# Value products of two neighbouring heads issued alternately in the two column halves, in the first block's mixers

**Trace summary.** One profiled execution on the slowest core, in us unless ns is written; L12 is line 12 of the kernel. 1 busy time (PEld: TensorE's weight loads), 2 busy tenths in 40 slices (PEclk: granted clock), 3 DMA queues, 4 the chain that ended last, 5 costly groups with the idle time before them and its releaser, 6 DMA issues.

```text
span 2787.5 us, 29502 instructions
## 1 busy us (share of the span) xinstructions
PE 2608.7 (94%) x12430; PEld 1938.4 (70%) x12430; DVE 1216.1 (44%) x1682; ACT 832.7 (30%) x1168; POOL 453.2 (16%) x352
## 2 busy tenths in 40 slices
PE   8999999999999999999999999999989799877874
PEld 6888887657888888888887658888866558432221
DVE  4333346534553445535356425543434654431114
ACT  4222332254322233223332354222223432210012
POOL 3201230003210233202210003211212112000001
PEclk9999999999999999999999999999999999989897
DMA  4232252102332333333232102433231200469992
GB/s 160 83 111 94 74 210 76 61 1 76 136 134 93 125 102 121 129 134 130 76 106 76 46 1 77 159 128 121 98 113 49 84 1 4 167 273 422 422 419 108
DMA packets 56217, 348.38 MB, mean 125 GB/s; under 512 B 6258, under 2 KB 6258, under 8 KB 19602
## 3 DMA queue, kind: packets, MB, share of 16 engines
q1 hardware_dynamic: 48690, 317.66, 30.4%
q0 software_dynamic: 4944, 20.40, 2.0%
q10 hardware_dynamic: 2448, 8.39, 0.7%
HBM read 329.65 MB, written 16.78 MB: 124 GB/s over the span
## 4 chain that ended last, share of the span: by engine, by line
PE 88%; DVE 5%; DMA 3%; issue 2%; ACT 2%; POOL 1%; POOLq 0%; SPq 0%; DVEq 0%; ACTq 0%
PE psum L200 87%; DMA expert_ring<-moe_in 1%; PE psum L203 1%; DMA expert_ring<-moe_down 1%; DVE mixer_arena L230 1%; DVE x L230 1%; ACT mixer_arena L218 1%; DVE small L239 0%; POOL square_sum L222 0%; DVE mixer_arena L222 0%; ACT mixer_arena L219 0%; DVE w_lo L222 0%; DVE square_sum L222 0%; DVE experts_arena L227 0%; ACT w_hi L219 0%
## 5 line engine op out<-in xcount | busy, mean ns | idle before, releaser
L200 PE MATMUL psum<-h_hi,w_hi 128*128 128x512 f32 x1904 | 754.1, 396 | 11.1 <-ACT h_hi L219 9.5
L222 DVE TENSOR_TENSOR w_lo<-ring,w_hi 128x1024 fp32r<-128x1024 f32 x358 | 462.1, 1301 | 651.9 <-ACT w_hi L219 651.4
L200 PE MATMUL psum<-h_lo,w_hi 128*128 128x512 f32 x1904 | 744.9, 391 | 1.5 <-DVE w_lo L222 0.8
L200 PE MATMUL psum<-h_hi,w_lo 128*128 128x512 f32 x1904 | 744.1, 391 | 0.0
L219 ACT ACTIVATE w_hi<-ring 128x1024 fp32r<-128x1024 f32 x358 | 370.5, 1039 | 762.5 <-PE psum L200 700.5
L200 PEld LDWEIGHTS psum<-h_hi,w_hi 128*128 128x128 f32 x1904 | 359.5, 189 | 94.2 <-issue 17.3
L200 PEld LDWEIGHTS psum<-h_lo,w_hi 128*128 128x128 f32 x1904 | 359.6, 189 | 82.1 <-issue 4.9
L200 PEld LDWEIGHTS psum<-h_hi,w_lo 128*128 128x128 f32 x1904 | 359.3, 189 | 75.1
L200 PE MATMUL psum<-hidden_hi,w_lo 128*128 128x512 f32 x704 | 273.9, 389 | 0.0
L200 PE MATMUL psum<-hidden_hi,w_hi 128*128 128x512 f32 x704 | 273.9, 389 | 0.0
L200 PE MATMUL psum<-hidden_lo,w_hi 128*128 128x512 f32 x704 | 273.9, 389 | 0.0
(11 more groups left out here) (197 smaller groups left out, 2062.4 us busy)
## 6 DMA issues: line engine op xcount, KB each, us to landing
ring<-ffn_in SPq DMA_DIRECT2D x88, 1024.0 KB, 5.6
expert_ring<-moe_in SPq DMA_DIRECT2D x64, 1024.0 KB, 23.7
ring<-ffn_out SPq DMA_DIRECT2D x32, 1024.0 KB, 4.9
expert_ring<-moe_down SPq DMA_DIRECT2D x32, 1024.0 KB, 25.6
ring<-w_mod SPq DMA_DIRECT2D x24, 1024.0 KB, 4.9
ring<-mix_w_in SPq DMA_DIRECT2D x20, 1024.0 KB, 4.9
ring<-ffn_out SPq DMA_DIRECT2D x16, 512.0 KB, 4.3
ring<-mix_w_out SPq DMA_DIRECT2D x8, 1024.0 KB, 4.9
```

Source lines behind the costliest of these rows:

```text
L200: return self.e.matmul(out, lhsT, rhs, start=start, stop=stop, skip_group_check=loose) if self.e else UNBUILT
L222: return self.e.tensor_tensor(out, a, b, op) if self.e else UNBUILT
```

**Timings so far.**

| | us |
|---|---|
| median of 3 runs | 2793.21 |
| lowest to highest | 2792.24 to 2796.97 |
| the profiled execution, its time | 2789.36 |
| its span in the trace | 2787.5 |
| TensorE busy | 2608.7 (94%) |
| VectorE busy | 1216.1 (44%) |
| ScalarE busy | 832.7 (30%) |
| GpSimd busy | 453.2 (16%) |

**Reference program.**

```python
def stick_breaking(q, k, v):
    def block(args):
        z = jnp.einsum("bqhd,bkhd->bhqk", qi, k) * scale
        log_beta = jax.nn.log_sigmoid(z)
        log_not = jnp.where(mask, jax.nn.log_sigmoid(-z), 0.0)
        remain = lax.cumsum(log_not, axis=3, reverse=True) - log_not
        w = jnp.where(mask, jnp.exp(log_beta + remain), 0.0)
        return jnp.einsum("bhqk,bkhd->bqhd", w.astype(v.dtype), v)
...
def hybrid_mixer(h, ...):
    y_conv = conv_module(u_conv, conv_w, conv_b, conv_ln_g, conv_ln_b)
    y_sb = stick_breaking(sb(q_sb), sb(k_sb), sb(v_sb)).reshape(B, S, D_SB)
    y_r = retention(rotary(rt(q_r), pos), rotary(rt(k_r), pos), rt(v_r))
    y_r = jax.nn.silu(g_r.astype(jnp.float32)) * head_norm(y_r, ret_norm_g)
    return jnp.concatenate([y_conv, y_sb, y_r.astype(h.dtype)], axis=-1) @ w_out
```

**Change tried.** The value products of heads 2p and 2p+1 are computed by one function call: for each of the four key tiles, the matmul of the one head (columns 0 to 63) is followed by that of the other (columns 64 to 127). A pair starts when both heads' weights are there, signals once for both, and its bank is claimed for both readers. The calls move accordingly: retention's pairs go behind the third product of queries and keys, and behind the first stick-breaking scores, ahead of the value projection; stick-breaking's pairs go ahead of the mix (the sums over later keys) of every second head, and the last pair into the output projection. ScalarE and VectorE read the two results one behind the other, and ScalarE's order of weight splits and retention copies is adapted.

```diff
--- before.py
+++ after.py
@@ -863,10 +863,11 @@
             m.then_inc(*turned.inc((L, half)))
         for j in range(4):
             product(e, KD, *h, QK_BANKS[j], ("qk", L, j), lambda n: (projected.at((L, Q_SB + 2 * j + n)),))
-            if j:
-                ret_mix_tensor(e, L, j - 1)
+            if j == 2:
+                ret_mix_tensor(e, L, 0)
             ret_scores_tensor(e, L, j)
         sb_scores_tensor(e, L, 0)
+        ret_mix_tensor(e, L, 2)
         for t in range(NT):
             claim(e, V_BANKS[t], projected.at((L, V_SB + t)))
         k0 = 0
@@ -884,14 +885,13 @@
                               w_lo[:, b, c], k0 + k == 0, k0 + k == KD - 1, (), ())
             k0 += kn
             m.then_inc(*products.inc(("sub", s), *[("v", L)] * (k0 == KD)))
-        ret_mix_tensor(e, L, RET_HEADS - 1)
 
         for i in range(SB_HEADS):
             if i + 1 < SB_HEADS:
                 sb_scores_tensor(e, L, i + 1)
+            if i and i % 2 == 0:
+                sb_out_tensor(e, L, i - 2)
             sb_mix_tensor(e, L, i)
-            if i:
-                sb_out_tensor(e, L, i - 1)
             if i in (0, 3):
                 ret_centre_tensor(e, L, i // 3)
             elif i in (1, 5):
@@ -937,7 +937,7 @@
             for k in range(4, KD - 1):
                 part(n, k)
             if n == 0:
-                sb_out_tensor(e, L, SB_HEADS - 1)
+                sb_out_tensor(e, L, SB_HEADS - 2)
         for n in range(2):
             part(n, KD - 1).then_inc(*products.inc((("mix_out", L, 0), n), *[("sub", subs[1])] * n))
 
@@ -977,15 +977,17 @@
                 m.then_inc(*suffixed.inc((L, i, kt)))
 
     def sb_out_tensor(e, L, i):
-        rows, w = rows_of(i), soft(L, 3 + i % 2)
-        claim(e, SB_OUT, y_lo_v.at((L, Y_SB + i // 2, i % 2)))
-        e.wait_ge(*sb_weight.at((L, i, 2)))
+
+        claim(e, SB_OUT, *(y_lo_v.at((L, Y_SB + i // 2, p)) for p in range(2)))
+        for h in (i, i + 1):
+            e.wait_ge(*sb_weight.at((L, h, 2)))
         for kt in range(NT):
             off, n = SB_PART[kt][0], T - kt * P
             e.wait_ge(*projected.at((L, V_SB + kt)))
-            m = e.matmul(psum[rows, SB_OUT, kt * P:T], mix_tile(L, V_SB + kt)[:, i * HEAD:(i + 1) * HEAD], w[:, off:off + n],
-                         kt == 0, kt == NT - 1)
-        m.then_inc(*sb_mixed.inc((L, i)))
+            for h in (i, i + 1):
+                m = e.matmul(psum[rows_of(h), SB_OUT, kt * P:T], mix_tile(L, V_SB + kt)[:, h * HEAD:(h + 1) * HEAD],
+                             soft(L, 3 + h % 2)[:, off:off + n], kt == 0, kt == NT - 1)
+        m.then_inc(*sb_mixed.inc((L, i), (L, i + 1)))
 
     def ret_scores_tensor(e, L, i):
         rows = rows_of(i)
@@ -1001,15 +1003,17 @@
         m.then_inc(*ret_scored.inc((L, i)))
 
     def ret_mix_tensor(e, L, i):
-        rows, s = rows_of(i), soft(L, 1 + i % 2)
-        claim(e, SPARE, ret_copied.at((L, i)))
+
+        claim(e, SPARE, *(ret_copied.at((L, h)) for h in (i, i + 1)))
         for kt in range(NT):
             n, c = T - kt * P, SB_PART[kt][0]
             e.wait_ge(*v_turned.at((L, kt // 2)))
-            e.wait_ge(*ret_decayed.at((L, i, kt)))
-            at = V_R * T + kt * CW + i * HEAD
-            m = e.matmul(psum[rows, SPARE, kt * P:T], mix_mem[L][0][:, at:at + HEAD], s[:, c:c + n], kt == 0, kt == NT - 1)
-        m.then_inc(*ret_mixed.inc((L, i)))
+            for h in (i, i + 1):
+                e.wait_ge(*ret_decayed.at((L, h, kt)))
+                at = V_R * T + kt * CW + h * HEAD
+                m = e.matmul(psum[rows_of(h), SPARE, kt * P:T], mix_mem[L][0][:, at:at + HEAD], soft(L, 1 + h % 2)[:, c:c + n],
+                             kt == 0, kt == NT - 1)
+        m.then_inc(*ret_mixed.inc((L, i), (L, i + 1)))
 
     def ret_centre_tensor(e, L, n):
         claim(e, SPARE, ret_centred.at((L, n)))
@@ -1085,7 +1089,8 @@
         for i in range(SB_HEADS):
             if i + 1 < SB_HEADS:
                 sb_scores_vector(e, L, i + 1)
-            if i:
+            if i and i % 2 == 0:
+                sb_out_vector(e, L, i - 2)
                 sb_out_vector(e, L, i - 1)
             conv(5)
             if i in (0, 3):
@@ -1107,7 +1112,8 @@
                                            ALU.mult).then_inc(*conv_normed.inc())
                     e.wait_ge(*conv_normed.now())
                     e.tensor_scalar(a, a, W("conv_ln_b", at, at + 1), None, ALU.add).then_inc(*conv_normed.inc((L, n)))
-        sb_out_vector(e, L, SB_HEADS - 1)
+        for i in (SB_HEADS - 2, SB_HEADS - 1):
+            sb_out_vector(e, L, i)
         for j in range(D // CW):
             split_lo(e, 2)
             for n in range(2):
@@ -1212,12 +1218,15 @@
             e.wait_ge(*turned.at((L, half)))
             e.activation(mix_tile(L, V_R + half), psum[:, TURN_BANKS[half], :], ACT.Copy).then_inc(*v_turned.inc((L, half)))
         split_hi(e, 2)
-        for i in range(3):
-            split_hi(e, 2)
+        split_hi(e, 4)
+        for i in range(2):
             ret_copy_scalar(e, L, i)
+        split_hi(e, 2)
         sb_scores_scalar(e, L, 0)
-        split_hi(e, 4)
-        ret_copy_scalar(e, L, 3)
+        split_hi(e, 2)
+        for i in (2, 3):
+            ret_copy_scalar(e, L, i)
+        split_hi(e, 2)
         for i in range(SB_HEADS):
             if i + 1 < SB_HEADS:
                 sb_scores_scalar(e, L, i + 1)
@@ -1227,7 +1236,8 @@
             for bi, (a, b) in enumerate(SB_SPANS):
                 e.wait_ge(*suffixed.at((L, i, 0 if bi == 0 else SB_ORDER[-1])))
                 e.activation(w[:, a:b], psum[:, SB_BANKS[i % 2][bi], 0:b - a], ACT.Exp).then_inc(*sb_weight.inc((L, i, bi)))
-            if i:
+            if i and i % 2 == 0:
+                sb_out_scalar(e, L, i - 2)
                 sb_out_scalar(e, L, i - 1)
             if i in (0, 3):
                 n = i // 3
@@ -1259,7 +1269,8 @@
                 for n in range(2):
                     e.wait_ge(*conv_silu.at((L, n)))
                     e.activation(y_high(L, Y_CONV + n), mix_tile(L, ACC + n), ACT.Copy).then_inc(*y_hi.inc((L, Y_CONV + n, 0)))
-        sb_out_scalar(e, L, SB_HEADS - 1)
+        for i in (SB_HEADS - 2, SB_HEADS - 1):
+            sb_out_scalar(e, L, i)
         for j in range(D // CW):
             split_hi(e, 2)
             for n in range(2):
```

**Forecast.** TensorE was taken as the bound (busy 187.66 of 190 us where the change acts). Per block 13.8 - 2.3 - 3.8 - 1.0 = 6.7 us, 13.4 in all: from 2793.2 to about 2780 us, 2770 to 2786 in 8 of 10 cases.

**Outcome.** Change in run time: -0.17%.

| | us |
|---|---|
| before, median of 20 runs | 2793.36 (2790.84 to 2797.69) |
| changed, median of 20 runs | 2789.09 (2785.44 to 2792.87) |
| ratio | 0.9983, 95% interval 0.9976 to 0.9990 |
| span of the profiled executions, before and changed | 2787.5 and 2786.5 |

The kernel became faster by 4.3 us, or 0.17%. The forecast was 13.4 us, and its range ended at 2786. A gain under 0.2% had been given a chance of 0.04.

A forecast was written before the change was run, and what follows sets the result against it.

The forecast's parts named there:

- 27.6 us of value products removed: In both mixers: six value products of 2.3 us go, 13.8 us a block, 27.6 us in both.
- A pair of heads' value products costs what one head's costs: Value products on TensorE: 16 alternating matmuls for two heads take 2.37 us, about one head's 2.3 us.
- the rival that the alternating matmuls would not overlap: Value products: nothing is removed, lost cover and later copies stay, about 2800 us; chance of slower 0.03.
- VectorE's scaling of the values loses the product that covered it, 2.3 us: Behind the value projection: TensorE's wait grows from 2.05 to about 4.4 us, 2.3 us back a block.
- What that wait does besides: Behind the value projection: only the wait of about 4.4 us was counted, with no term for matmuls behind it.
- Scores wait a little more, about 1 us with the last copies: Scores closer behind the mix wait some 0.3 us three times; two copies precede the last product: 1 us a block.
- The output projection gives 3.8 us back: End of each block: projection starts 4.7 us sooner after mix 6, GpSimd's low parts only 0.9 us sooner: 3.8 us back.
- GpSimd's chain: Ahead of the output projection: weights, two copies of 0.6 us, normalisation, gates; ends only about 0.9 us sooner.

**Why the prediction fell short.**

The forecast was 13.4 us less, from 2793.2 to 2780 us: 27.6 us of value products removed, minus what waits and later copies give back. The direction was right and the size was not: 4.3 us. The main cause is TensorE's granted clock, a term that the sum did not have. The forecast priced the waits that grow and took every matmul behind them at full speed (2.4 GHz). The change makes TensorE wait longer behind the value projection, for VectorE to scale the values, and several times in a row at the output projection. Behind both the clock falls to half (1.2 GHz) for some microseconds, and by the profiled executions this gives back about 9.6 us more than the forecast allowed. Over the timed executions the mean granted clock fell from 0.9672 to 0.9631. One minus the clock, times the span, is what the half clock costs if TensorE never idles: it grew by 11.2 us, while the rest of the span became 16.0 us shorter. Filling the wait behind the value projection with matmuls whose results nobody reads, with nothing removed, took the changed kernel from 2789.1 to 2776.2 us. The same filling made the kernel before 8.9 us faster, so a part of that loss was there already.

Point by point, for one block:

- **A pair of heads' value products costs what one head's costs.** Right. Sixteen alternating matmuls take 2.37 us, eight of one head took 2.37. The Trainium skill describes this in "TensorE: Matmul & The Clock Gate", section "Part 3: Packing small matmuls — row/col tiling": matmuls on different parts of the array run concurrently. The trace agrees, at a factor of two for two column halves. 13.8 us of TensorE time go, and the rival that the alternating matmuls would not overlap is out.
- **VectorE's scaling of the values loses the product that covered it, 2.3 us.** Right. The wait went from 2.05 to 4.34 us in both blocks.
- **What that wait does besides.** This step failed: the forecast put the matmuls behind the wait at full speed and so at nothing extra. At full clock it is 10.13 us from the start of the score matmuls behind the wait to the start of the next head's. The kernel before showed 10.13 us in the first block and 14.79 us in the second, at a granted clock of 0.83 between 1560 and 1590 us; the changed kernel showed 15.45 and 15.84 us. So by these two executions the change pays 5.3 us more in the first block and 1.1 in the second. With retention's pairs alone, whose only longer wait is this one, the kernel took 2794.3 us against 2793.7 before: four products less over both blocks, 9.2 us, bought nothing. The trace of before held the sign: the same wait of 2.05 us had already cost 4.7 us in one of its two blocks, and the forecast was worked out from the first block alone.
- **Scores wait a little more, about 1 us with the last copies.** Right, at 0.7 us: from the third head's scores to the pair of heads 4 and 5 the change gains 6.2 of the 6.9 us removed there.
- **The output projection gives 3.8 us back.** The mechanism was right, the size was not: 5.4 us. GpSimd's low parts of the convolution end behind ScalarE's two copies and VectorE's two subtractions for the pair, and TensorE, which starts the projection 6.0 us earlier, waits four times, 2.88 us together. The forecast let GpSimd's chain end 0.9 us sooner, counted from the end of head 6's sums over later keys, and it ended about 0.8 us sooner. The waits, with the 0.9 us lost at the restarts behind them, are the 3.8 us of the forecast. But it took the matmuls behind them at full speed; they ran at half clock, and that is the 1.6 us it missed. With retention's normalisation and the gates put ahead of the two copies, nothing else changed, the waits shrank to 0.26 us, the clock stayed at 1.00 between 630 and 650 us, and the kernel took 2780.0 us, 9.1 us less than the changed one.

The sum of the measured terms is 13.8 - 2.3 - 5.3 - 0.7 - 5.4 = 0.1 us for the first block and 13.8 - 2.3 - 1.1 - 0.7 - 5.4 = 4.3 us for the second, 4.4 together. The trace has 4.2 us at the last pair of value products of the second block. That the timed medians also differ by 4.3 us is partly luck: the profiled spans differ by 1.0 us, mostly because the last 32 matmuls of the program, the same in both kernels behind the same waits, took 16.4 us before and 19.3 us in the changed kernel, and the profiled execution of the kernel before lies 4.0 us under its median.

The Trainium skill's "TensorE: Matmul & The Clock Gate", section "Part 1: The HAM clock gate (the "warmup" mystery)", says that the throttled clock is the default and that activity releases it. The trace agrees in the changed kernel: behind the wait of 4.34 us the granted clock is 0.50 between 540 and 550 us, 0.82 in the next 10 us and 1.00 between 560 and 600 us, with TensorE busy. The Trainium skill's "TensorEngine Tiling (Array Packing)", section "Performance Considerations", warns that tiling speeds up TensorE but not the reading of PSUM; here that is the pair's two copies of 1.20 us together and its two subtractions of 1.41 us, one behind the other ahead of the gates, where before one of each stood there.

What stays open is how the loss divides. Filling the wait of the kernel before, 2.05 us in each block, made it faster by 4.7 to 10.9 us and raised its mean granted clock from 0.9672 to 0.9707; one fall costs 4.7 us, so both figures point at a fall in both blocks in most executions, where the profiled one had a single fall. The change would then add 1.7 us behind the value projection instead of the 6.4 us of the profiled executions, and the timed medians give 4.0 us. Retention's pairs alone speak for the larger figure: with 1.7 us they should have gained 2.9 us, and they gained nothing, with an interval from 2.2 us slower to 2.8 us faster. A part of the 11.2 us lies elsewhere, as in the last 32 matmuls, and whether the change causes that part is not shown. That the clock is the term that was missing does not hang on it.

**What to carry to other kernels.**

When a faster engine will wait longer, price the matmuls behind the wait at both levels of the clock, and read the granted clock of every repetition of the stage, not of the first one only. Work that is taken from TensorE just where it covered another engine comes back once as the wait and may cost a second time by the clock. Before pairing results, look at what stands behind their readers on the other engines; moving a longer chain ahead of two copies was worth 9.1 us here, twice the whole change, and moving eight convolution taps behind the scaling of the values, another reordering that removes no work, 9.4 us.

**What the runs showed of the hardware.**

- The same wait of 2.05 us, in one execution of the kernel before, left the clock at 1.00 in the first block and was followed by a fall in the second, where the 14.79 us to the next scores were 4.7 us too long. With stick-breaking's pairs alone the wait was 2.05 us as well, and the clock fell in both blocks (0.83 in each of the two stretches). Waits of 4.34 us were followed by a fall in each of the six cases profiled, and waits of 2.25 us in both cases. Where matmuls filled the place, a wait of 0.33 us was followed by none in two cases, and one of 0.91 us by none in the first block and by a shorter fall in the second (13.26 us to the next scores).
- Short waits in a row were followed by a fall as well: 0.84, 0.91, 0.85 and 0.28 us at the output projection, and a matmul that took 0.39 us took 0.63. Each such wait also cost 0.2 to 0.3 us beyond itself, because matmuls in an unbroken row start 0.23 us apart though each lasts 0.39 us.
- Work whose results nobody reads can pay. Four extra matmuls a block, in a wait of 4.34 us, made the changed kernel 12.9 us faster, and two in a wait of 2.05 us made the kernel before 8.9 us faster.
